# A hybrid decoder layer on one core: the first tile's projection in another order, with nine attention steps between its units

## The chip, the cores and the metric

The kernel runs on one core of a Trainium2 chip. The metric is the device time of one launch in microseconds. Engines are named TensorE (PE in the profile; PEld is its weight load), VectorE (DVE), ScalarE (ACT), GpSimd (POOL) and SyncE (SP); SP and ACT also issue plain DMAs, POOL issues the gathers.

## The reference

One decoder layer over 1024 positions of width 1024, in float32:

```
xn   = RMSNorm(x);  proj = xn @ w_in          # 1024 x 3072: q, k, v of 8 heads A, then of 4 heads B
A: q, k normed per head, partial rope; causal dilated windows (128,1), (512,4), (2048,16) mixed by their denominators
B: q, k normed per head, partial rope; two softmax maps, a = p0 - lambda * p1; a @ v
h = x + concat[headnorm(A), subln(B)] @ w_out
y = h + PEER(RMSNorm(h))                      # 8 heads: top 16 of 128 x 128 product keys;
                                              # sum over the 128 picks of gelu(u . xn) * gate * v
```

PEER fetches, for each of 1024 positions, 128 rows of `peer_u` and 128 rows of `peer_v`, 4 KB each: about 1.07 GB in all.

## The kernel before

The 1024 positions are 8 tiles of 128. The program is written out by hand, engine by engine, and each engine runs its own list in order; semaphores join them. All lists are made by one double loop: stages e from -1 to 8, and in a stage the slots s (18 in stage -1, 64 in a full one). Every operation is put at a place (stage, slot), and in a slot each engine has a fixed order of what it does. A slot has no length in time: it only says what stands behind what on an engine.

Projection. `w_in` is cut into 12 chunks of 256 columns (4 heads of 64): four of queries, four of keys, four of values. A unit (`class Unit`) is one chunk for one tile: 16 matmuls into a PSUM bank (`project`, L859). In the slot of the unit ScalarE sums the squares of the four heads and takes the root (`square_unit`, L1132 and L1136); in the next slot VectorE takes the reciprocal and ScalarE copies the scaled unit out (`keep_unit`, L1148; for values a plain copy, L1142); in the next VectorE rotates it (`rotate_unit`); in the third slot after the unit TensorE turns it (`turn_unit`, L874, two transposes) and ScalarE copies the turned pair into QT or KT (`keep_turn`, L1163). Tile 0's 12 units stand in slots 3 to 14 of stage -1, in the order of `EARLY_ORDER`: all queries, all keys, all values. The chunks come through a ring of five buffers (`load_w_in`, L611). Units of tiles 1 and 2 follow in stage 0, those of tiles 3 to 7 in stages 1 and 2.

In stage -1, x of tiles 1 and 2 is normed as well (`norm_x`, L1114 to L1119 on ScalarE), turned by TensorE (`turn_x`, L827, eight transposes into the two banks of `pT`) and copied out by VectorE (`keep_xT`, L1301).

Attention. Tile t's step k (k from 0 to 58) stands in slot `slot_of(t, k)` of stage t; for tile 0 that is slot k + 5 of stage 0. Steps 0 to 15 each make one map's scores (`scores`, L903), mask and find the row maximum on VectorE (`attention`, L1364), and exponentiate on ScalarE (`exp_scores`, L1192); the weights of map k-1 are turned by TensorE (`turn_p`, L919, into `pT`), copied out by ScalarE (`keep_pT`, L1201), and multiplied with the values in the step after (`times_v`, L937). Steps 18 to 26 norm the result, multiply by `w_out` (`out_proj`, L962) and norm again; the later steps make the PEER queries and select the picks. Before the change no step of tile 0 starts until the last of its 12 units is kept.

PEER. When a head's picks are known, GpSimd issues one gather for 128 rows of `peer_u` (L766) and later of `peer_v` (L777), through rings of five and six buffers; VectorE multiplies and sums the u rows (L1551), ScalarE makes the selecting weights, TensorE adds the v rows (L1031). The gathers of tile t run beside the attention of tile t+1.

On ScalarE, in a slot: `exp_scores`, `keep_unit` of the last slot's unit, `keep_pT`, `square_unit` of this slot's unit, `keep_turn` of the unit three slots back, `norm_x`. Lambda's exponential (`exp_lam`, L1127) stands at the end of slot 10 of stage -1. On TensorE, in a slot: scores, values product, unit, turned pair, turned weights, turned x.

## Time and profile before

| what | us |
|---|---|
| median of 3 runs (lowest, highest) | 3379.3 (3361.75, 3394.07) |
| profiled execution, its own time | 3383.15 |
| its span, first to last instruction | 3381.1 |
| busy in the span: PE / DVE / POOL / ACT | 2502.2 / 2129.7 / 2090.5 / 862.0 |
| mean granted TensorE clock | 0.85 of full speed |
| read from memory | 1197.10 MB, 356 GB/s over the span |

Times in the rows are microseconds from the first instruction; "[0.45 <-ACT big L1163]" at the end of a row is the idle time of that engine before it and what ended it. A matmul in float32 shows as two instructions. The clock column is the granted TensorE clock as a share of full speed.

### The profile page before, as it was taken

How to read it: one execution, taken by the hardware profiler on the slowest of the kernel's cores; microseconds unless marked ns; L12 is line 12 of the kernel's file. 1: busy time of each engine (PE TensorE's matmuls, PEld its weight loads, DVE VectorE, ACT ScalarE, POOL GpSimd, SP SyncE). 2: the span in 40 equal slices, each digit the busy share in tenths (PEclk: the TensorE clock that was granted, in tenths of full speed). 3: DMA queues.
4: the chain of work that ended last, by engine and by line, in shares of the span. 5: the costliest groups of instructions: out<-in, count | busy, mean ns of one | idle time of the engine just before them, and what ended most of it. 6: DMA issues, size and time to landing. Idle time of an engine off the chain costs nothing.

```text
span 3381.1 us, 33090 instructions
## 1 busy us (share of the span) xinstructions
PE 2502.2 (74%) x10304; PEld 1255.2 (37%) x10304; DVE 2129.7 (63%) x5664; ACT 862.0 (25%) x2635; POOL 2090.5 (62%) x2164
## 2 busy tenths in 40 slices
PE   8968888769888687658766687658777578765555
PEld 6754445435455233323333233323333133331111
DVE  2585557855579555885569655784658746596442
ACT  5334633125331231113211232112311123111111
POOL 0377666775667666666666656665666645666665
PEclk9988989989999788888888888888888788986777
DMA  9499999998999999999999999999899978999998
GB/s 307 174 342 379 346 371 392 401 363 305 377 379 376 401 358 373 406 374 355 331 393 389 360 337 353 405 368 331 312 377 406 360 271 312 385 400 354 368 370 318
DMA packets 382029, 1207.21 MB, mean 357 GB/s; under 512 B 43424, under 2 KB 84384, under 8 KB 381856
## 3 DMA queue, kind: packets, MB, share of 16 engines
q0 software_dynamic: 294912, 1073.87, 83.8%
q1 hardware_dynamic: 82528, 130.84, 10.8%
q8 instruction: 83, 1.36, 0.2%
q10 hardware_dynamic: 4416, 0.40, 0.1%
q14 instruction: 90, 0.74, 0.1%
HBM read 1197.10 MB, written 7.86 MB: 356 GB/s over the span
## 4 chain that ended last, share of the span: by engine, by line
PE 36%; DVE 17%; issue 16%; POOL 11%; DMA 9%; another core or an unknown queue 6%; ACT 4%; SPq 0%; DVEq 0%; ACTq 0%; POOLq 0%
PE psum L1031 15%; DVE big L1551 7%; PE psum L859 6%; POOL big L777 5%; POOL big L766 5%; DMA big<-in_peer_v,big 5%; PE psum L903 4%; PE psum L937 3%; DMA big<-in_peer_u,big 3%; PE psum L962 3%; PE psum L996 2%; PE psum L919 1%; DVE big L1364 1%; DVE big L1482 1%
## 5 line engine op out<-in xcount | busy, mean ns | idle before, releaser
L1031 PE MATMUL psum<-big 128*64 128x512 f32 x4096 | 1250.3, 739 | 543.2 <-issue 532.2
L777 POOL DMA_INDIRECT big<-in_peer_v,big x1024 | 1009.3, 986 | 603.1 <-issue 268.3
L766 POOL DMA_INDIRECT big<-in_peer_u,big x1024 | 1035.0, 1011 | 536.0 <-issue 311.9
L1551 DVE CUSTOM_DVE_ANT_0 big<-big,psum 128x1024 f32<-128x1024 f32 x714 | 859.7, 1218 | 359.0 <-DMA big<-in_peer_u,big 287.0
L1031 PEld LDWEIGHTS psum<-big 128*64 128x64 f32 x4096 | 317.0, 160 | 1200.3 <-issue 1184.8
L1177 ACT ACTIVATE big<-big 128x64 f32<-128x64 f32 x1024 | 296.7, 341 | 893.8 <-PE psum L1031 413.3
L1551 DVE CUSTOM_DVE_ANT_0 big<-big 128x1024 f32<-128x1024 f32 x310 | 375.2, 1226 | 80.1 <-DMA big<-in_peer_u,big 64.8
L1364 DVE CUSTOM_DVE_ANT_0 big<-psum,big 128x512 f32<-128x512 f32 (+3 forms) x192 | 110.7, 577 | 405.8 <-PE psum L903 203.9
L996 PEld LDWEIGHTS psum<-big 128*128 128x128 f32 x2048 | 254.7, 201 | 99.1 <-issue 84.4
L996 PE MATMUL psum<-big 128*128 128x128 f32 x2048 | 274.6, 289 | 18.9 <-ACT big L1245 11.9
L903 PE MATMUL psum<-KT,big 64*128 64x512 f32 (+3 forms) x384 | 193.8, 589 | 64.2 <-issue 43.0
L937 PE MATMUL psum<-V,big 128*128 128x64 f32 (+1 forms) x864 | 152.4, 336 | 81.3 <-ACT big L1201 44.7
L937 PEld LDWEIGHTS psum<-V,big 128*128 128x128 f32 x864 | 134.9, 240 | 143.7 <-ACT big L1201 75.3
L1201 ACT ACTIVATE big<-psum 128x128 f32<-128x128 f32 (+7 forms) x96 | 62.5, 651 | 431.6 <-remote 186.0
L1192 ACT ACTIVATE big<-big 128x128 f32<-128x128 f32 (+7 forms) x128 | 99.2, 775 | 197.4 <-issue 100.7
L859 PE MATMUL psum<-big,KT 128*128 128x256 f32 x576 | 137.7, 395 | 6.5 <-ACT V L1142 3.7
L859 PE MATMUL psum<-big 128*128 128x256 f32 x560 | 135.6, 397 | 0.0
L962 PE MATMUL psum<-big 128*128 128x512 f32 x256 | 124.8, 632 | 12.8 <-issue 10.4
L903 PEld LDWEIGHTS psum<-KT,big 64*128 64x128 f32 x384 | 63.3, 207 | 184.9 <-issue 149.9
L859 PEld LDWEIGHTS psum<-big 128*128 128x128 f32 x560 | 107.6, 198 | 51.2 <-issue 37.3
L859 PEld LDWEIGHTS psum<-big,KT 128*128 128x128 f32 x576 | 112.0, 199 | 29.7 <-issue 13.9
L1318 DVE RECIPROCAL big<-big 128x4 f32<-128x4 f32 x64 | 11.2, 175 | 164.9 <-ACT big L1136 118.7
(141 smaller groups left out, 2128.1 us busy)
## 6 DMA issues: line engine op xcount, KB each, us to landing
big<-in_w_peer_q SPq DMA_DIRECT2D x104, 512.0 KB
big<-in_w_in SPq DMA_DIRECT2D x24, 1024.0 KB, 11.8
big<-in_peer_u,big POOLq DMA_INDIRECT x1024
big<-in_peer_v,big POOLq DMA_INDIRECT x1024
big<-in_w_out SPq DMA_DIRECT2D x2, 4096.0 KB, 23.2
big<-in_w_out SPq DMA_DIRECT2D x16, 512.0 KB
big<-in_w_in SPq DMA_DIRECT2D x28, 256.0 KB
V<-in_w_in SPq DMA_DIRECT2D x20, 256.0 KB
```

What stands on the lines that cost most here:

```text
L766: nc.gpsimd.indirect_dma_start(out=u_ring[:, g % RU, :], out_offset=None, in_=peer_u, in_offset=bass.IndirectOffsetOnAxis(ap=idx[:, t % 2, ...
L777: nc.gpsimd.indirect_dma_start(out=v_ring[:, g % RV, :], out_offset=None, in_=peer_v, in_offset=bass.IndirectOffsetOnAxis(ap=idx_v[:, t % ...
L859: last = nc.tensor.matmul(bank[:, 0:CUT], xnT(u.tile)[:, k, :], w, start=(k == 0), stop=(k == KC - 1), skip_group_check=True)
L903: nc.tensor.matmul(score_bank(t, m, c), QT[half, pair, :], KT[half, pair, n:n + w], start=True, stop=True)\
L937: last = nc.tensor.matmul(dst, turned[:, k, :], V[:, k, c0:c0 + w], start=(k == 0), stop=(k == t))
L962: last = nc.tensor.matmul(out_bank(t, n), turned[:, k, :], w[:, n * COLS:(n + 1) * COLS], start=(k == 0), stop=(k == KC - 1))
L996: last = nc.tensor.matmul(pT[:, j % 2, i * P:(i + 1) * P], w[:, k, i * P:(i + 1) * P], turned[:, 2 * part_ + k, :], start=(kp == 0 and i = ...
L1031: last = nc.tensor.matmul(pAcc[half_rows(c), n, :], sel[:, (g + c) % RD, :], v_ring[:, (g + c) % RV, n * COLS:(n + 1) * COLS], start=False ...
L1177: e.activation(sel[:, g % RD, :], folded, ACT.Copy, scale=act[:, t % 2, c, q:q + 1])\
L1192: e.activation(row_, row_, ACT.Exp, bias=neg_max[:, m:m + 1], scale=-1.0, accum_out=den[:, m:m + 1]).then_inc(p_ready.sem, 1)
L1364: v.tensor_tensor_reduce(out=S[:, buf, n0:n1], in0=src, in1=mask[:, SEQ - reach(t) + n0:SEQ - reach(t) + n1], scale=-SCALE, scalar=neg_max ...
L1551: v.tensor_tensor_reduce(out=row_, in0=row_, in1=hn_ps if g >= MOVE_PICK else hn[:, hn_buf(t), :], scale=1.0, scalar=0.0, op0=ALU.mult, op ...
```

## The change

The order of tile 0's chunks becomes query, key, value for the first group of four heads, then for the second, and so on. Steps 0 to 8 of tile 0's attention are put into slots 9 to 17 of stage -1 (`WOVEN`, `step_place`, `step_at`); step 9 and on stay in stage 0. The waits of `scores` and `times_v` for tile 0 are now for the chunk that the map needs. In stage -1 the turned pairs no longer use bank `pO_b` but the second bank of `pT` ("T"), which turned x and turned weights use as well, so `turn_x`, `turn_unit` and `turn_p` get waits for one another's copies (`counts`). From the seventh unit on only the two `pAcc` banks take units. On SP's queue the constants (masks, gains, iota) go from slot 10 to slot 2, two of the three chunks for tiles 1 and 2 go from slot 12 to the start of stage 0, and there the load of `w_out` stands first.

```diff
-EARLY_ORDER = Q_CHUNKS + K_CHUNKS + V_CHUNKS
+MID_ORDER = Q_CHUNKS + K_CHUNKS + V_CHUNKS
+EARLY_ORDER = tuple(c[i] for i in range(4) for c in (Q_CHUNKS, K_CHUNKS, V_CHUNKS))
...
-LOAD_CHUNKS = EARLY_ORDER + EARLY_ORDER + LATE_ORDER
+LOAD_CHUNKS = EARLY_ORDER + MID_ORDER + LATE_ORDER
...
+WOVEN = (9, 10, 11, 12, 13, 14, 15, 16, 17)
...
+def step_place(t, k):
+
+    return lin(-1, WOVEN[k]) if t == 0 and k < len(WOVEN) else lin(t, slot_of(t, k))
...
-        self.turn_bank = "S" if e > 0 and s + 3 < OFFSET + 20 else "O"
+        self.turn_bank = "T" if e < 0 else "S" if e > 0 and s + 3 < OFFSET + 20 else "O"
...
-            self.bank = (("acc", 0), ("acc", 1), ("O", 0))[n % 3]
+            self.bank = (("acc", 0), ("acc", 1), ("O", 0))[n % 3] if n < 6 else ("acc", n % 2)
...
-def step_at(t, s):
-
-    for k in range(SLOTS - OFFSET):
-        if slot_of(t, k) == s:
+def step_at(e, s):
+
+    if e < 0:
+        return WOVEN.index(s) if s in WOVEN else None
+    for k in range(len(WOVEN) if e == 0 else 0, SLOTS - OFFSET):
+        if slot_of(e, k) == s:
             return k
...
-            return pS[:, 1, :] if u.turn_bank == "S" else pO_b
+            return {"S": pS[:, 1, :], "T": pT[:, 1, :], "O": pO_b}[u.turn_bank]
...
                     if e < 0 and s == 12:
-                        for l in range(MID_LOAD, MID_LOAD + RY):
-                            load_w_mid(l)
+                        load_w_mid(MID_LOAD)
...
-                    if e < 0 and s == 10:
+                    if e < 0 and s == 2:
                         load_consts()
                     if e == 0 and s == 0:
+                        load_w_out_first()
+                        load_x2(0)
+                        for l in range(MID_LOAD + 1, MID_LOAD + RY):
+                            load_w_mid(l)
                         for m in range(RW):
                             load_w(m)
-                        load_x2(0)
-                        load_w_out_first()
...
+            counts = {"x": 0, "p": 0, "unit": 0}
+
             def turn_x(t):
+                if t < EARLY and counts["unit"]:
+                    pe.wait_ge(turn_kept, counts["unit"])
+                if t < EARLY and counts["p"]:
+                    pe.wait_ge(pT_ready.sem, counts["p"])
+                counts["x"] += 1
...
                 if u.turn:
                     pe.wait_ge(turn_kept, u.turn)
-                else:
-                    pe.wait_ge(keys_kept, 2)
+                if u.turn_bank == "T":
+                    pe.wait_ge(xnT_ready, counts["x"])
+                counts["unit"] += 1
...
             def scores(t, m, c):
-                if m == 0 and c == 0:
+                if t == 0:
+                    if m % 4 == 0:
+                        pe.wait_ge(turn_kept, chunk_unit(0, K_CHUNKS[m // 4]).turn + 1)
+                    if m == 0:
+                        pe.wait_ge(keys_kept, 2)
+                    if m > 1:
+                        pe.wait_ge(s_masked, m - 1)
+                elif m == 0 and c == 0:
                     pe.wait_ge(turn_kept, turns_of(t))
...
+                if t == 0:
+                    pe.wait_ge(xnT_ready, counts["x"])
+                    counts["p"] += 1
                 if a:
                     pe.wait_ge(pT_ready.sem, pT_ready.at(t, a))
...
             def times_v(t, a):
                 pe.wait_ge(pT_ready.sem, pT_ready.at(t, a + 1))
+                if t == 0 and a in (0, 4, 8, 10):
+                    chunk = V_CHUNKS[a // 4 if a < HEADS_A else 2 + (a - HEADS_A) // 2]
+                    pe.wait_ge(proj_kept, chunk_unit(0, chunk).n + 1)
+                elif a == 0:
+                    pe.wait_ge(proj_kept, products_of(t))
                 if a == 0:
-                    pe.wait_ge(proj_kept, products_of(t))
                     bank_free(t, 2, ("O", 0), ("O", 1))
```

`bank_free` works with `step_place` instead of `slot_of`; on ScalarE and VectorE the step of a slot comes from the new `step_at`. Nothing else differs.

## Rows read from the trace of the kernel before

**Rows 1.** The page's queues: name, kind, packets, MB, share of 16 engines' span

```profile
q0 software_dynamic: 294912, 1073.87, 83.8%
```

**Rows 2.** Windows: length, busy us (x instructions) by engine, granted clock, DMA share, GB/s

```profile
63.20:69.00 5.80, 4.46 (x26) 3.06 (x25) 1.71 (x12) 3.72 (x16) 0.00 (x0) 0.99 1.06 381
...
97.70:112.00 14.30, 14.24 (x36) 6.48 (x37) 0.01 (x1) 0.77 (x2) 2.01 (x7) 1.00 0.20 67
...
700.00:3380.00 2680.00, 1922.62 (x7652) 875.54 (x7652) 1693.05 (x4325) 602.04 (x1651) 1692.70 (x1730) 0.84 0.96 362
```

**Rows 3.** Timeline of TensorE, projection: start, length, engine, line, operation, count, idle before

```profile
34.20 3.62 PE L859 MATMUL psum<-big,KT 128*128 128x256 f32 x16
...
55.10 1.04 PE L827 MATMUL psum<-ident,V 128*128 128x128 f32 x8
55.98 3.62 PE L859 MATMUL psum<-big,KT 128*128 128x256 f32 x16
59.44 0.38 PE L874 MATMUL psum<-ident,big 128*128 128x128 f32 x2
```

**Rows 4.** Timeline of TensorE, attention steps of tile 0

```profile
66.53 0.43 PE L937 MATMUL psum<-V,big 128*128 128x64 f32 x2 [0.16 <-ACT big L1201]
...
72.24 0.79 PE L903 MATMUL psum<-KT,big 64*128 64x128 f32 x2
...
86.06 0.80 PE L937 MATMUL psum<-V,big 128*128 128x128 f32 x2 [0.37 <-ACT big L1201]
```

**Rows 5.** Timeline of ScalarE, projection and first attention steps

```profile
26.14 0.22 ACT L1132 ACTIVATE big<-psum 128x64 f32<-128x64 f32 x1 [1.01 <-PE psum L859]
...
27.11 0.30 ACT L1136 ACTIVATE big<-big 128x4 f32<-128x4 f32 x1
...
36.72 1.05 ACT L1114 ACTIVATE KT<-V 128x1024 f32<-128x1024 f32 x1
...
38.42 1.15 ACT L1119 ACTIVATE V<-V,big 128x1024 f32<-128x1024 f32 x1 [0.23 <-DVE big L1297]
...
42.45 0.93 ACT L1148 ACTIVATE big<-psum,big 128x64 f32<-128x64 f32 x4 [0.65 <-PE psum L874]
...
44.44 0.36 ACT L1163 ACTIVATE big<-psum 128x256 f32<-128x256 f32 x1
...
52.12 1.28 ACT L1127 ACT_TABLE_LOAD   x1
...
64.16 0.40 ACT L1192 ACTIVATE big<-big 128x128 f32<-128x128 f32 x1 [0.47 <-DVE big L1364]
64.47 0.19 ACT L1192 ACTIVATION_READ_ACCUMULATOR big<-big 128x1 f32 x1
...
66.23 0.26 ACT L1201 ACTIVATE big<-psum 128x128 f32<-128x128 f32 x1
```

**Rows 6.** A table load between squares and root in stage 0; all on that line

```profile
192.24 1.28 ACT L1136 ACT_TABLE_LOAD   x1
193.53 0.30 ACT L1136 ACTIVATE big<-big 128x4 f32<-128x4 f32 x1
...
L1136 ACT ACT_TABLE_LOAD  x26: 1283/1283/1283, 192.2 to 1009.3; - x26
```

**Rows 7.** Chunk six, issued at 22.26: its landing; window after the constants' issue

```profile
DMA to landing us min/median/max: 11.7/11.7/11.7
...
50.20:53.07 2.87, 2.87 (x16) 2.56 (x15) 1.34 (x9) 2.59 (x5) 0.00 (x0) 1.00 0.49 94
```

**Rows 8.** Granted clock in two windows; TensorE's rows after an idle stretch

```profile
69.00:75.00 6.00, 6.00 (x21) 4.30 (x19) 1.20 (x8) 2.88 (x13) 0.00 (x0) 0.50 1.03 409
...
174.00:175.00 1.00, 0.00 (x0) 0.00 (x0) 1.00 (x3) 1.00 (x11) 0.50 (x1) 0.87 1.00 397
...
179.03 1.22 PE L1009 MATMUL psum<-keysT,big 128*128 128x128 f32 x4 [8.51 <-ACT big L1253]
180.04 6.06 PE L859 MATMUL psum<-big,KT 128*128 128x256 f32 x16
```

More of the change, by code:

```diff
@@ L138, with chunk_unit @@
 MOVE_PICK = PICKS * IN_PSUM + 2 * (SLOTS + OFFSET + 1 - ROWS_AT)
-def step_at(t, s):
-    for k in range(SLOTS - OFFSET):
-        if slot_of(t, k) == s:
-            return k
-    return None
+def step_at(e, s):
[3 more added lines that the diff above has]
+        if slot_of(e, k) == s:
+            return k
+    return None
+def chunk_unit(tile, chunk):
+    return next(u for u in UNITS if u.tile == tile and u.chunk == chunk)
 def x_at(e, s, back):
@@ L541, in stages @@
             for e in range(-1, LAST_STAGE + 1):
-                yield e, e if 0 <= e < TILES else None
+                yield e, max(e, 0) if e < TILES else None
         def slots(e):
@@ L878, in bank_free @@
             def bank_free(e, k, *banks):
-                s = slot_of(e, k)
-                done = [u.n for u in UNITS if u.bank in banks and u.slot < lin(e, s)]
+                place = step_place(e, k)
+                done = [u.n for u in UNITS if u.bank in banks and u.slot < place]
                 if done:
                     pe.wait_ge(proj_kept, max(done) + 1)
-                turns = [u.turn for u in UNITS if not u.is_v and u.slot + u.pause + 3 < lin(e, s)]
+                turns = [u.turn for u in UNITS if not u.is_v and u.slot + u.pause + 3 < place]
                 if ("O", 1) in banks and turns:
@@ L888, in scores @@
             def scores(t, m, c):
-                if m == 0 and c == 0:
-                    pe.wait_ge(turn_kept, turns_of(t))
-                    if t:
-                        pe.wait_ge(qt_loaded.sem, qt_loaded.at(t - 1, 1))
-                        pe.wait_ge(selected.sem, selected.at(t - 1, PH))
-                    else:
-                        pe.wait_ge(xnT_ready, EARLY)
-                        pe.wait_ge(keys_kept, 2)
-                elif t:
+                if t == 0:
[6 more added lines that the diff above has]
+                elif m == 0 and c == 0:
+                    pe.wait_ge(turn_kept, turns_of(t))
+                    pe.wait_ge(qt_loaded.sem, qt_loaded.at(t - 1, 1))
+                    pe.wait_ge(selected.sem, selected.at(t - 1, PH))
+                else:
                     pe.wait_ge(s_masked, part(t, m, c))
-                elif m > 1:
-                    pe.wait_ge(s_masked, m - 1)
                 pair, half = m // 2, slice(m % 2 * HD, (m % 2 + 1) * HD)
@@ L1070, in _ @@
                     re, r = rows_at(e, s)
-                    k = None if tf is None else step_at(tf, s)
+                    k = None if tf is None else step_at(e, s)
                     if e < 0 and s == 0:
@@ L1261, in _ @@
                             make_sel(g)
-                    k = None if tf is None else step_at(tf, s)
+                    k = None if tf is None else step_at(stage, s)
                     if k is not None:
@@ L1588, in _ @@
                         weigh(j)
-                    k = None if tf is None else step_at(tf, s)
+                    k = None if tf is None else step_at(e, s)
                     if k is not None:
```

## The prediction

> **What bounds the kernel now.** I read the page's queue table first: the gathers of expert rows (the software queue) take 83.8% of the span of 16 DMA engines [rows 1]. The windows by stage say where: from 700 us to the end the DMA engines are busy 0.96 of the time, but from 97.7 to 112 us only 0.20 [rows 2]. So the body is paced by gathers whose bytes the change doesn't touch, and the front end of tile 0, before the first gather can be told which rows to fetch, is a chain of single operations. A shift of that chain's end should move the whole run by as much; the change can be worth no more than that.
>
> In the chain, TensorE sets the pace of the projection: a unit of 16 matmuls takes 3.46 us (55.98 to 59.44), the pair of turns behind it 0.2, a turned x 0.9 [rows 3]. The sixth unit starts at 34.20 [rows 3]. The attention steps come after it, one at a time: the scores of step 8 start at 72.24, the last values product at 86.06 [rows 4]. A step is short on TensorE (a values product of 0.43) and waits for ScalarE's copy each time (0.16 ahead of that one) [rows 4].
>
> **The change, part by part.** Write U0 to U11 for the units in slots 3 to 14 and step k for slot 9+k, k from 0 to 8. From step 8 on all goes on as before, so I work out when the scores of step 8 start, on the axis of the trace of before.
>
> *Order of the chunks.* Same 12 units, same matmuls; U0 to U4 are still fed by the first five chunks, whose loads don't move. Cost nothing.
>
> *Constants moved up.* Masks, gains and iota now go out ahead of the sixth chunk on SP's queue. That chunk landed 11.7 us after its issue at 22.26, so at 33.96, and U5 started at 34.20: slack 0.24 [rows 3, 7]. The masks are 288 KB (128 partitions by 384 columns, 4 and 2 bytes), 0.8 us at 381 GB/s [rows 2]; the gains go element by element, and the stretch in which they ran, 50.20 to 53.07, had the DMA engines 0.49 busy at 94 GB/s: 1.4 us more [rows 7]. From nothing (other order on the queues) to 0.8+2.9; I take 2.4, less the slack, so U5 starts at 36.4 rather than 34.2.
>
> *Woven steps.* TensorE itself gets some 0.5 us a step, an estimate: the scores at 72.24 took 0.79 at half clock, the other two are shorter [rows 4, 8]. The price is on ScalarE, whose order in a slot is: exponential of step k, scaling copy of the last slot's unit (0.93), copy of the turned weights k-1 (0.26), squares and root of this slot's unit (0.97+0.30), copy of the turned pair (0.36), and for an x its norm (2.8, from 36.72 to 39.57) [rows 5]; an exponential with its accumulator read takes 0.50 [rows 5]. Roots and exponentials now alternate, and each change reloads a table, 1.28 [rows 5, 6]. Root chain in a slot: 0.97+1.28+0.30+0.36 = 2.9. The slots, one by one:
> - 9: U5 ends 39.9, scores 0, U6 40.1 to 43.6, turned pair 43.8. The turn of x 1 now waits for the pair's copy, since both use the same two banks: 43.6+2.9 = 46.5. Stall 2.7. Turned x at 47.4.
> - 10: U7 47.7 to 51.1, weights 0 turned at 51.7. ScalarE: 0.26+2.9. The values product of step 0 (first in slot 11) waits by its bank for that slot's pair copy: 54.9. Stall 3.2.
> - 11: U8 55.1 to 58.6, weights 1 at 59.0. ScalarE from 54.9: norm of x 2 2.8, table 1.28, exponential 0.50, scaling 0.93, copy 0.26: 60.7. Stall 1.7.
> - 12: U9 60.9 to 64.4, weights 2 at 64.9; x 2 waits for 0.26+2.9: 68.1. Stall 3.2. Turned at 69.0.
> - 13: U10 69.4 to 72.9, weights 3 at 73.5; copy 73.8. Stall 0.3.
> - 14: U11 74.0 to 77.5, weights 4 at 77.8. ScalarE from 73.8: 2.9+1.28+0.50+0.93+0.26: 79.7. Stall 1.9.
> - 15 and 16 hold no unit; a step each at about 1.0, so scores 8 start at about 81.7.
>
> The stalls sum to 13.0. Against 72.24 the chain is 9.5 us later. Unknown are the waits between engines that I set at 0.05 to 0.2 each. Without any stall and with the constants hidden it would be 81.7-13.0-2.2 = 66.5, 5.7 earlier; that is the lower end.
>
> The row on the table load decides much here: the load at 192.24 lasts 1.28 us and the root follows at 193.53 with no idle time between them [rows 6]. The Trainium skill (ScalarE: Activation LUTs, What ACT_TABLE_LOAD costs) puts a switch at about 2.66 us, the load and a drain of 1.38; six of the switches stand in the stalls above, so by the page the chain would be some 8 us later still. The trace shows no drain, so I keep 1.28.
>
> *Loads of stage 0.* SP's first entry is now the 4 MB for the output projection, which waits for U11 (77.5); 0.5 MB of x, two chunks of 1 MB and four of 0.5 MB queue behind it. 8.5 MB at 381 GB/s is 22 us [rows 2]: all there by 100, the 4 MB by 88. The rest of the attention, whose last values product moves from 86.06 to about 95.6, hides the 4 MB; without that cover the output projection would wait for what they are late. Cost nothing. Nothing is added to GpSimd's queue.
>
> *Sum.* Profiled execution 3383.15 (span 3381.1 and 2.05 around it) + 9.5 = 3392.7. The median of the runs shown, 3379.3, is 3.9 below that execution, so for a median 3379.3+9.5 = 3389.
>
> **The rivals.**
> - The clock falls as well. Before, in the thin stretch after 63.2 us it went from 0.99 to 0.50 [rows 2, 8]. A unit begun at the low level (1.2 GHz) took 6.06 instead of 3.62 us, after TensorE had been idle 8.5 [rows 8]. If the stalls lower it for U7 to U11, 5 x 2.44 = 12.2 more: 21.7 later, 3401. It counts as slower by over 1% (34 us) only from ten units at the low level, 24.4, so U12 to U16 behind the attention would have to be caught too. Against it: in the stretch of 8.5 idle the clock was still mostly high at 174 to 175, some four us in [rows 8], and no stall above passes 3.2. The Trainium skill (TensorE: Matmul & The Clock Gate, HAM oscillation) says that bursts of matmuls with waits between them can each start at the low clock; on the fall itself the trace agrees, on units with short waits between no row here decides.
> - A switch of tables costs more than its load. If each of the six switches in the stalls lost a second 1.28, that is 7.7 more: 17.2 later, 3396. Against it: no idle time stands behind the load at 192.24 [rows 6]. The page named above would have it so.
> - The weaving pays. If the stalls together stay under 13.0-9.5 = 3.5 us the change breaks even; with none and the constants hidden it is 5.7 earlier: 3374. For it: nine steps of latency move under dense matmuls. Against: it needs ScalarE to run without the alternation of tables, and on the root's line alone the trace of before has 26 such loads, each 1.28 [rows 6].
> - The shift is swallowed. If the gathers' pace in the body were set by something that doesn't move, the time would stay 3379. Against: the DMA engines stand nearly idle before the picks of tile 0 (0.20), so nothing is stored up there [rows 2].
>
> **How the numbers follow.** Chances: forecast 0.60 (3389), clock as well 0.13 (3401), dearer switches 0.04 (3396), weaving pays 0.10 (3374), swallowed 0.13 (3379). The runs of before spread by 16 us to each side, so a median of a few may be 8 or so off. A range from 3366 to 3408 leaves out about 2 in 10 at most. A measurement of this kernel can tell about 1%, 34 us, from no change. All five centres lie inside 3345.5 to 3413; only the upper tail of the clock case and stray medians lie beyond: faster 0.03, same 0.91, slower 0.06.
>
> **What would show it.** In the changed profile: table loads in alternation on the root's and the exponential's lines between 40 and 80 us, some eight more than before; TensorE waiting 2.5 to 3.3 us ahead of both turns of x and of the first values product, for the copy of a turned pair; U5 waiting for its chunk; scores of step 8 at 80 to 84 us; the last values product at about 95.6; the rest shifted by the same 9 to 10. I am wrong if the scores of step 8 stand ahead of 72, if no table loads stand between the units, or if the body's length changes by more than the front's.

## The result: ten microseconds later, by waits where they were expected

| | before | after |
|---|---|---|
| median, 20 runs each | 3377.46 us | 3387.76 us |
| lowest and highest | 3361.75 to 3394.51 | 3375.0 to 3407.0 |
| ratio after/before | | 1.0041, 95% interval 1.0025 to 1.0057 |
| profiled execution | 3383.15 us (span 3381.1) | 3380.17 us (span 3378.4) |
| last values product of tile 0 starts | 86.06 us [rows 4] | 96.24 us |
| first gather of the `u` rows | 143.88 us | 154.03 us |
| table loads on ScalarE up to 100 us | 3 | 11 |

The kernel became 0.41% slower: 13.9 us by the ratio, 10.3 by the difference of the medians, against 9.5 in the forecast. This is inside the 1% that was called no change. The two profiled executions taken alone say the opposite (3380.17 against 3383.15): executions of one kernel lie over 30 us apart, so the shift has to be read inside the front end.

TensorE's timeline of the changed kernel, every row of the woven stretch that waited over 1 us, with the eighth unit, the scores of step 8 and the last values product (start and length in us; idle time ahead of the row and what ended it in brackets; L880 units, L848 turned x, L926 scores, L967 values products, L1193 the copy of a turned pair, L1231 the copy of turned weights):

```profile
36.03 3.69 PE L880 MATMUL psum<-big,KT 128*128 128x256 f32 x16 [2.42 <-issue]
46.69 1.10 PE L848 MATMUL psum<-ident,V 128*128 128x128 f32 x8 [2.68 <-ACT big L1193]
48.13 5.41 PE L880 MATMUL psum<-big,KT 128*128 128x256 f32 x16
57.02 0.41 PE L967 MATMUL psum<-V,big 128*128 128x64 f32 x2 [2.74 <-ACT KT L1193]
62.56 0.43 PE L967 MATMUL psum<-V,big 128*128 128x64 f32 x2 [1.10 <-ACT big L1231]
69.90 1.09 PE L848 MATMUL psum<-ident,V 128*128 128x128 f32 x8 [3.07 <-ACT big L1193]
81.47 0.43 PE L967 MATMUL psum<-V,big 128*128 128x64 f32 x2 [1.02 <-ACT big L1231]
83.37 0.49 PE L926 MATMUL psum<-KT,big 64*128 64x128 f32 x2
...
96.24 0.79 PE L967 MATMUL psum<-V,big 128*128 128x128 f32 x2 [0.37 <-ACT big L1231]
```

The fifth unit used to be followed by the sixth without a gap at 34.20 [rows 3]; now TensorE waits 2.42 for chunk six. Both later turns of x and the first values product wait 2.7 to 3.1 for the copy of a turned pair. The unit at 48.13 takes 5.41 instead of some 3.67: the granted clock fell in it (windows in the last section).

ScalarE's timeline behind the first of these waits (L1166 the root of a unit's norm, L1222 an exponential):

```profile
44.77 1.28 ACT L1166 ACT_TABLE_LOAD   x1
46.07 0.30 ACT L1166 ACTIVATE big<-big 128x4 f32<-128x4 f32 x1
46.27 0.36 ACT L1193 ACTIVATE big<-psum 128x256 f32<-128x256 f32 x1
46.65 1.28 ACT L1222 ACT_TABLE_LOAD   x1
49.80 0.40 ACT L1222 ACTIVATE big<-big 128x128 f32<-128x128 f32 x1 [1.87 <-DVE big L1394]
```

Table load, root, copy, and only then the turn of x at 46.69. The load at 46.65 costs nothing, though: it is done before the exponential's own wait of 1.87 for the scores ends. The same holds for the load at 69.86, ahead of a wait of 1.73. A load in front of a root, whose input is there, is paid in full, as the run without roots shows below.

The first gather, and the windows behind it (start and end, length, busy us and instructions of PE, PEld, DVE, ACT and POOL, granted clock, DMA share, GB/s), first of the changed kernel:

```profile
154.03 1.11 POOL L780 DMA_INDIRECT big<-in_peer_u,big  x1 [0.39 <-issue]
...
153.00:238.00 85.00, 58.25 (x334) 52.02 (x332) 76.47 (x236) 31.33 (x152) 64.33 (x97) 0.87 0.93 342
238.00:310.00 72.00, 62.51 (x262) 37.61 (x262) 45.17 (x119) 22.89 (x64) 51.85 (x59) 0.94 0.99 365
```

and of the kernel before, ten us earlier:

```profile
143.00:228.00 85.00, 58.10 (x333) 51.89 (x331) 77.15 (x236) 31.59 (x153) 64.62 (x96) 0.87 0.93 342
228.00:300.00 72.00, 62.54 (x262) 37.62 (x262) 45.13 (x119) 22.90 (x64) 51.93 (x59) 0.94 0.99 366
```

The body is the same, 10.15 us later. From the last values product to the first gather it is 57.79 us after and 57.82 before, so nothing was given back or added on the way, and the later loads of stage 0 were hidden.

### The profile page after: what moved, and what is told of

It reads as the page before. It is cut to its first block, busy times and chain, and to the rows that moved or that the text cites. A ratio compares the mean times of both kernels' runs of the same rounds, so it can differ in the third digit from the quotient of the medians.

```text
span 3378.4 us, 33104 instructions
## 1 busy us (share of the span) xinstructions
PE 2493.1 (74%) x10304; PEld 1246.5 (37%) x10304; DVE 2130.3 (63%) x5664; ACT 868.9 (26%) x2643; POOL 2088.4 (62%) x2164
## 3 DMA queue, kind: packets, MB, share of 16 engines
q8 instruction: 84, 1.38, 0.2%
## 4 chain that ended last, share of the span: by engine, by line
PE 33%; DVE 21%; issue 16%; POOL 11%; DMA 10%; another core or an unknown queue 6%; ACT 4%; DVEq 0%; SPq 0%; POOLq 0%; ACTq 0%
PE psum L1061 14%; DVE big L1581 9%; PE psum L880 6%; POOL big L791 6%; POOL big L780 5%; DMA big<-in_peer_u,big 5%; DMA big<-in_peer_v,big 5%; PE psum L926 4%; PE psum L967 3%; PE psum L992 2%; PE psum L1026 2%; PE psum L945 1%; DVE big L1512 1%; DVE big L1504 1%
## 5 line engine op out<-in xcount | busy, mean ns | idle before, releaser
L926 PE MATMUL psum<-KT,big 64*128 64x512 f32 (+3 forms) x384 | 192.2, 583 | 52.9 <-issue 30.7
L967 PE MATMUL psum<-V,big 128*128 128x64 f32 (+1 forms) x864 | 145.8, 325 | 71.7 <-issue 34.6
L967 PEld LDWEIGHTS psum<-V,big 128*128 128x128 f32 x864 | 128.8, 230 | 133.6 <-issue 73.1
L1231 ACT ACTIVATE big<-psum 128x128 f32<-128x128 f32 (+7 forms) x96 | 62.5, 651 | 420.9 <-remote 173.2
L1222 ACT ACTIVATE big<-big 128x128 f32<-128x128 f32 (+7 forms) x128 | 99.1, 774 | 198.6 <-DVE big L1394 111.9
L880 PE MATMUL psum<-big,KT 128*128 128x256 f32 x576 | 139.9, 400 | 7.6 <-ACT V L1172 3.4
L880 PE MATMUL psum<-big 128*128 128x256 f32 x560 | 134.7, 395 | 0.0
L992 PE MATMUL psum<-big 128*128 128x512 f32 x256 | 121.5, 618 | 16.4 <-DVE big L1451 10.6
L926 PEld LDWEIGHTS psum<-KT,big 64*128 64x128 f32 x384 | 61.7, 201 | 173.7 <-issue 132.0
L880 PEld LDWEIGHTS psum<-big 128*128 128x128 f32 x560 | 106.9, 196 | 50.8 <-issue 37.0
L880 PEld LDWEIGHTS psum<-big,KT 128*128 128x128 f32 x576 | 113.2, 201 | 31.7 <-issue 15.6
```

The source lines that it names most:

```text
L880: last = nc.tensor.matmul(bank[:, 0:CUT], xnT(u.tile)[:, k, :], w, start=(k == 0), stop=(k == KC - 1), skip_group_check=True)
L926: nc.tensor.matmul(score_bank(t, m, c), QT[half, pair, :], KT[half, pair, n:n + w], start=True, stop=True)\
L967: last = nc.tensor.matmul(dst, turned[:, k, :], V[:, k, c0:c0 + w], start=(k == 0), stop=(k == t))
L992: last = nc.tensor.matmul(out_bank(t, n), turned[:, k, :], w[:, n * COLS:(n + 1) * COLS], start=(k == 0), stop=(k == KC - 1))
L1222: e.activation(row_, row_, ACT.Exp, bias=neg_max[:, m:m + 1], scale=-1.0, accum_out=den[:, m:m + 1]).then_inc(p_ready.sem, 1)
```

## The experiments

The measure in every run is the start of tile 0's last values product (86.06 before, 96.24 after), and what TensorE waited for ahead of it. It is read from one profiled execution of each kernel; two kernels went through a second one, which moved it by 2.3 and 3.9 us. Behind that stands the ratio of the times, which can't tell 5 us apart by itself. Line numbers in the rows shift with each edit; the tiles tell which operation it is.

| kernel | last values product | against 86.06 | time against before, 95% interval |
|---|---|---|---|
| changed kernel | 96.24 (second execution 98.49) | +10.2 | 1.0041 (1.0025 to 1.0057) |
| nothing woven | 98.42 | +12.4 | 1.0036 (1.0013 to 1.0060) |
| roots left out | 89.39 | +3.3 | 1.0027 (1.0002 to 1.0052) |
| pairs in their old bank | 90.83 | +4.8 | 0.9998 (0.9972 to 1.0024) |
| two masks only moved up | 99.92 (second execution 96.06) | +13.9 | 1.0050 (1.0026 to 1.0075) |
| old kernel, new order | 86.45 | +0.4 | 1.0000 (0.9974 to 1.0027) |
| old kernel, constants moved up | 89.19 | +3.1 | 0.9995 (0.9968 to 1.0021) |
| nothing woven, pairs in old bank | 96.85 | +10.8 | 1.0047 (1.0017 to 1.0077) |
| the same, three banks for all units | 91.73 | +5.7 | 1.0016 (0.9986 to 1.0046) |
| inverse root on VectorE | 86.40 | +0.3 | 1.0003 (0.9975 to 1.0031) |
| the same, x normed earlier | 84.55 | -1.5 | 0.9975 (0.9955 to 0.9995) |

Over these eleven kernels the mean shift of the front is 5.8 us, and the mean change of the time is 0.17% of 3379 us, 5.8 too. That the two agree to the digit is chance, with intervals of some 8 us to each side for one kernel. But the four kernels whose front ends over 10 us later are also the four slowest, 0.36 to 0.50%, and the other seven lie between -0.25 and 0.27%: the front's shift goes through to the end.

### Order alone, within the changed kernel

```diff
-WOVEN = (9, 10, 11, 12, 13, 14, 15, 16, 17)
+WOVEN = ()
```

> The changed kernel with no step woven (the nine steps stand behind the units again); the new order of the chunks, the early constants and the shared banks stay. My theory (the loss comes from ScalarE's chain of squares, table load, root and copies once exponentials stand between roots): the only table switches between 40 and 80 us are the old ones; U5 still waits some 2 us for its chunk, each turn of x waits 1.6 us for the copy of the turned pair (squares 0.97, root 0.3, copy 0.36, no load), the last values product comes at 89.0 to 90.5 us, the run is 3 to 5 us above before. Rival (the order, the constants and the shared banks make the loss, the weaving is free): last values product at 95 to 97, 9 to 11 us above before.

Measured: 98.42, later than with the weaving. My expectation missed by eight us, and with it fell the reading that the woven steps were the loss and the rest of the change was free. Without a single woven step TensorE still waited 2.46 for chunk six, 1.40 and 2.68 ahead of the turns of x, and at a place that I had not looked at. TensorE's tenth unit, and what ScalarE did before it (L1144 and L1149 norm of x, L1157 lambda's exponential, L1178 a scaling copy):

```profile
57.02 3.69 PE L880 MATMUL psum<-big,KT 128*128 128x256 f32 x16 [3.10 <-ACT big L1178]
```

```profile
51.71 1.04 ACT L1144 ACTIVATE KT<-V 128x1024 f32<-128x1024 f32 x1
...
53.40 1.15 ACT L1149 ACTIVATE V<-V,big 128x1024 f32<-128x1024 f32 x1 [0.23 <-DVE big L1327]
54.56 1.28 ACT L1157 ACT_TABLE_LOAD   x1
...
55.97 0.91 ACT L1178 ACTIVATE big<-psum,big 128x64 f32<-128x64 f32 x4
```

The diff gives the units from the seventh on two banks instead of three, since the third goes to the values products. The tenth unit then needs the bank of the eighth, whose scaling copy stands on ScalarE behind the norm of x and lambda's table load.

The attention behind the units ran at the low level here, a step in 1.55. TensorE's scores of steps 7 and 8:

```profile
83.05 0.79 PE L926 MATMUL psum<-KT,big 64*128 64x128 f32 x2
...
84.60 0.79 PE L926 MATMUL psum<-KT,big 64*128 64x128 f32 x2
```

From 76.00 to 84.60 the granted clock was 0.50 in this run; among the units of the changed kernel, from 70.00 to 83.37, it was 1.00.

### No roots in the first tile

```diff
+                if u.place[0] < 0:
+                    e.activation(rms_u[:, u.turn % 2], mean_u[:, u.turn % 2], ACT.Copy).then_inc(unit_root, 1)
+                    return
```

(and the same for the norms of the three tiles of x: a copy stands where the root was, so the table changes once, ahead of the first exponential, and not again before the last values product).

> The changed kernel with the roots of stage -1 left out (a plain copy in the place of each root, so the units and x are scaled by the wrong factor; the instruction count stays), so that no table switch stands between the units. My theory: the six switches of 1.28 us in TensorE's stalls go, 7.7 us, and with them the low clock in U7 (1.8 us): stalls ahead of the turns of x and of the first values product fall from 2.7 to 3.1 to some 1.4 to 1.9, last values product at 86.5 to 89 us, the run 0 to 4 us above before. Rival (the waits come from the shared banks, whatever stands on ScalarE): the stalls stay above 2.4, last values product at 94 or later, the run 8 or more above before.

```profile
46.51 1.09 PE L848 MATMUL psum<-ident,V 128*128 128x128 f32 x8 [1.31 <-ACT big L1199]
53.78 0.41 PE L967 MATMUL psum<-V,big 128*128 128x64 f32 x2 [1.37 <-ACT KT L1199]
64.14 1.09 PE L848 MATMUL psum<-ident,V 128*128 128x128 f32 x8 [1.70 <-ACT big L1199]
```

These are TensorE's three waits for pair copies: 2.68, 2.74 and 3.07 became 1.31, 1.37 and 1.70, 1.37 less each, which is one table load and 0.09. The front is 6.85 earlier. Of this the three waits are 4.1; the waits of 1.10 and 1.02 for turned weights went as well but for 0.22, and the unit that ran slow in the changed kernel, 1.7, ran at full speed here; the sixth unit started 1.19 later than in the changed kernel. (89.39 is 0.39 outside what I had expected.) So on the path a switch costs its load of 1.28, no more: the rival of dearer switches falls.

### Turned pairs back in their own bank

```diff
-        self.turn_bank = "T" if e < 0 else "S" if e > 0 and s + 3 < OFFSET + 20 else "O"
+        self.turn_bank = "S" if e > 0 and s + 3 < OFFSET + 20 else "O"
```

with it goes the wait of a turned x for the last pair's copy; the values products of the ninth head wait for the pairs instead of those of the first.

> The changed kernel with the turned pairs of stage -1 back in the bank pO_b, so that a turned x doesn't wait for their copy, and the values product of step 0 doesn't wait for that bank (the wait stands at the ninth head instead). Tables still alternate. Bank theory: the stalls at the first turn of x (2.7), the first values product (2.7) and the second turn of x (3.1) go, 8.5 us: last values product at 87 to 88, no new wait. My theory: ScalarE's own work with the switches is longer than a slot of TensorE, so a part comes back as a wait for the copy of turned weights, 4 to 5 us ahead of the second values product: last values product at 89 to 92, 3 to 6 us above before in time.

The waits for pair copies are gone (0.37 is left ahead of the second later turn of x, for turned weights), and one wait, the one expected, grew from 1.10 to 3.85 and took part of the gain. TensorE's second values product and the tenth unit:

```profile
58.58 0.43 PE L967 MATMUL psum<-V,big 128*128 128x64 f32 x2 [3.85 <-ACT big L1231]
58.85 5.36 PE L878 MATMUL psum<-big,KT 128*128 128x256 f32 x16
```

The three waits removed were 8.5 us; 5.4 of it arrived. The time can't be told from that of before. So the two things that make the waits, the shared banks and the switches of tables, are two prices of one chain: taking away either shortens each wait for a pair copy.

### Two of the six constants, not all six, ahead of chunk six

```diff
                     if e < 0 and s == 2:
-                        load_consts()
+                        load_masks()
+                    if e < 0 and s == 10:
+                        load_consts()
```

(`load_masks` issues the two masks, `load_consts` the other four.)

> The changed kernel with only the two masks early; gains and iota go back to slot 10 of SP's list. My theory: the sixth chunk is held up by the masks alone, 0.8 us less the slack of 0.24: U5 waits 0.6 us or so instead of 2.4, everything behind it moves by 1.8 us, last values product at 94 to 95, the run 7 to 9 above before. Rival (the small transfers cost nothing, the masks' bytes hold up the chunk): U5 still waits 2 us or more, last values product at 96. Second rival (a later wait takes the gain): U5 early, last values product still at 96.

The wait ahead of the sixth unit fell from 2.42 to 0.53, as expected: it is the four small transfers (16 KB in all) that are dear, not the masks' bytes. But the last values product came at 99.92, later than with all six and than each of the three expectations. TensorE's sixth unit, turns of x and the unit behind the first:

```profile
34.53 3.69 PE L885 MATMUL psum<-big,KT 128*128 128x256 f32 x16 [0.53 <-issue]
...
45.19 1.97 PE L853 MATMUL psum<-ident,V 128*128 128x128 f32 x8 [2.68 <-ACT big L1198]
47.81 5.65 PE L885 MATMUL psum<-big,KT 128*128 128x256 f32 x16
...
69.81 1.97 PE L853 MATMUL psum<-ident,V 128*128 128x128 f32 x8 [3.06 <-ACT big L1198]
```

The waits are those of the changed kernel; the work behind them ran at the low level of the clock (a turned x takes 1.04 to 1.10 otherwise). Whether the earlier start brings this about or the execution was only unlucky, one execution can't say, so the kernel went through a second one, unaltered (3396.59 us; a single time gives no ratio).

> The version in which only the two masks stand ahead of chunk six, unaltered, one more execution, because its first one lost the 1.9 us that it had gained ahead of the sixth unit to stretches at the low clock. My theory (these stretches differ between executions): the waits come out within 0.5 us of the first time (0.53, 2.68 and 3.06 ahead of the sixth unit and the turns of x), the units at the low clock are other ones or none, last values product between 93 and 98. Rival (an earlier start brings the same low clock each time): turns of x at 1.97 each again, last values product at 99.4 to 100.4.

The waits were 0.42, 2.68 and 3.07; the first turn of x again took 1.97 and the unit behind it 5.57, the second turn only 1.10; the last values product came at 96.06. The slow stretch behind the first wait came both times, the one behind the second once, so neither expectation was met whole.

### The changed kernel once more

> The changed kernel, unaltered, one more execution. My theory (the waits are the kernel's own, the low clock behind them differs from one execution to the next): the five waits ahead of the sixth unit, the two turns of x and the first two values products come out within 0.5 us of 2.42, 2.68, 3.07, 2.74 and 1.10; the seventh unit's time is anything between 3.7 and 5.7; last values product between 94.4 (no unit at the low clock) and 100. Rival (a wait of that length at that place brings the low clock every time): the eighth unit at 5.2 to 5.6 again and last values product within 0.5 of 96.24.

TensorE's rows at the same five places and the units behind them:

```profile
45.83 1.10 PE L848 MATMUL psum<-ident,V 128*128 128x128 f32 x8 [2.68 <-ACT big L1193]
47.37 5.26 PE L880 MATMUL psum<-big,KT 128*128 128x256 f32 x16
56.12 0.41 PE L967 MATMUL psum<-V,big 128*128 128x64 f32 x2 [2.74 <-ACT KT L1193]
56.36 5.36 PE L880 MATMUL psum<-big,KT 128*128 128x256 f32 x16
...
62.19 0.43 PE L967 MATMUL psum<-V,big 128*128 128x64 f32 x2
...
69.53 1.09 PE L848 MATMUL psum<-ident,V 128*128 128x128 f32 x8 [3.06 <-ACT big L1193]
71.44 5.15 PE L880 MATMUL psum<-big,KT 128*128 128x256 f32 x16
```

The execution took 3402.03 us. The waits of 2.68, 2.74 and 3.06 are the same to 0.01 us; chunk six cost 2.06 here. The clock is not the same: three units at 5.15 to 5.36 where the first execution had one at 5.41. The second values product, which had waited 1.10, waits no more, because the slow unit ahead of it gave ScalarE the time. The last values product stands at 98.49, 2.25 later than in the first execution of the same kernel, though the sixth unit started 1.12 earlier. So the stalls belong to the kernel, but for the one of 1.10. What the clock adds does not: from the sixth unit to the last values product it was 60.2 us in the first execution and 63.6 in the second.

It also limits the first experiment: at 98.42, unwoven, against 96.24 and 98.49 woven, no gain or loss by the weaving can be told. The unwoven execution had no unit at the low clock. With the units of the two woven ones put at 3.67 (1.74 less in the first; 1.59, 1.69 and 1.48 less, and 1.10 of wait back, in the second), they would stand at 94.5 and 94.8, an estimate. From the start of the sixth unit, which differs for reasons ahead of the weaving, that is 58.5 and 59.9 us against 61.5 unwoven: by this estimate the weaving gains 1.6 to 3.0 us. This is not at equal clock throughout: five steps of the unwoven attention took 1.55 each, where four at the high level took 1.04 on the mean in the kernel before (64.97 to 69.13). The difference, 2.6 us, is about all that the weaving gains, so by these rows it gains by what the clock was under the steps; no run holds the clock fixed, so this isn't shown.

### The parts alone, in the old kernel

```diff
-EARLY_ORDER = Q_CHUNKS + K_CHUNKS + V_CHUNKS
+EARLY_ORDER = tuple(c[i] for i in range(4) for c in (Q_CHUNKS, K_CHUNKS, V_CHUNKS))
```

> The kernel before with one edit: the first tile's chunks are loaded and projected in the order query, key, value by groups of heads. Nothing is woven, the constants stay where they were, the turned pairs stay in the bank of the old kernel. My theory (the order alone costs TensorE little; what costs is the company it has in the changed kernel: the constants ahead of chunk six, the banks shared with the turned pairs, the two banks left from unit six on): the last values product ends its stage at 85.5 to 87 (before: 86.06), the first u gather starts within 1.5 us of 143.88, two more table loads because the roots of the last two normalized units come after the exponential of lambda, and the total is within 0.2% of before. Rival (the order itself loses: a normalized unit's scaling copy is now never far from the next, and the roots that follow lambda's exponential pay table loads on the path): last values product at 92 or later, first gather at 149 or later, total 0.15 to 0.35% slower.

Measured 86.45 and a ratio of 1.0000: the order costs 0.4 us by itself, 1.0 when counted from the sixth unit, which started 0.6 earlier. Two more table loads came, as expected, at the root behind lambda's exponential (L1137) and at the first exponential of the attention (L1193):

```profile
53.30 1.28 ACT L1137 ACT_TABLE_LOAD   x1
...
62.23 1.28 ACT L1193 ACT_TABLE_LOAD   x1
```

With three banks for the units and a bank of its own for the pairs they are hidden but for that 1.0 at most.

```diff
-                    if e < 0 and s == 10:
+                    if e < 0 and s == 2:
                         load_consts()
```

> The kernel before with one edit: the six constants of the masks are issued by the sync queue at slot 2, ahead of chunk six, as in the changed kernel. My theory (a delay ahead of unit five is passed on whole): TensorE waits 2.0 to 2.5 ahead of the sixth unit (before: none, it starts at 34.20), the last values product of the stage starts at 88.0 to 88.5, the first u gather at 145.7 to 146.5, total plus 2 us (0.06%), too little to tell from no change by the times. Rival (the clock takes the delay up or adds to it, as it did in the run where only two of the six were moved): last values product outside 87.5 to 89, at 84 to 87 (swallowed) or 90 and later (a low-clock stretch in the units).

TensorE's sixth unit:

```profile
37.23 3.69 PE L859 MATMUL psum<-big,KT 128*128 128x256 f32 x16 [2.24 <-issue]
```

The sixth unit waited 2.24 (my forecast of the change had 2.2). The last values product came at 89.19, 3.1 later and 0.7 beyond the band that theory gave; 0.6 of it was there ahead of the wait, since the unit before it started at 31.15 instead of 30.53. No unit of tile 0 ran at the low clock. From the sixth unit to the last values product it is 51.96 us, against 51.86 before: the delay is passed on. The first gather came 4.3 later (148.19, expected 145.7 to 146.5), and the two units right behind the attention took 9.63 instead of 8.44.

### The parts together, without the weaving

The first experiment's kernel with the pairs in their old bank (the edit of the third experiment):

> The changed kernel with nothing woven (as the first unwoven run) and the turned pairs back in the bank that they had before, so that turning x no longer waits for the copies of pairs. Two banks for the units from the seventh on stay as in the changed kernel. My theory (two separate costs in the unwoven kernel: the shared bank of the turned pairs, and the two banks for units): the waits of 1.4 and 2.7 ahead of the two later turns of x fall under 0.5, the wait of 3.1 for a scaling copy ahead of the tenth unit stays at 2 or more, last values product at 93.5 to 95.5 (unwoven before: 98.42; changed kernel: 96.24). Rival (the shared bank was all of it, and the scaling copy comes in time once the turns are early): wait ahead of the tenth unit under 1, last values product at 91 or earlier. Second rival (the two banks are all of it): the gain of the turns turns into a longer wait there, last values product at 96.5 or later.

```profile
36.28 8.57 PE L878 MATMUL psum<-big,KT 128*128 128x256 f32 x32 [2.76 <-issue]
...
56.20 5.38 PE L878 MATMUL psum<-big,KT 128*128 128x256 f32 x16 [3.12 <-ACT big L1178]
```

The waits of 1.40 and 2.68 ahead of the turns of x went, the 3.12 for the scaling copy stayed, as my theory had it. But the last values product came at 96.85, not 93.5 to 95.5: the unit behind that wait ran at 5.38 and the two at 36.28 took 8.57 instead of the 7.14 that two took in the first experiment, some 3.1 us of low clock. (96.85 is in the band of the second rival, but its mechanism, a longer wait there, did not come.) Then with a third bank:

```diff
-            self.bank = (("acc", 0), ("acc", 1), ("O", 0))[n % 3] if n < 6 else ("acc", n % 2)
+            self.bank = (("acc", 0), ("acc", 1), ("O", 0))[n % 3]
```

> The unwoven kernel with the turned pairs in the bank that they had before, and with three banks for all twelve units instead of two from the seventh on. What is left of the change is the order of the chunks and the constants ahead of chunk six. My theory (the wait of 3.1 for a scaling copy ahead of the tenth unit comes from the two banks): that wait falls under 0.6, the low-clock stretch behind it goes, the only wait over 1.5 ahead of the scores is the one for chunk six (2.2 to 2.8), last values product at 88.5 to 91 (with two banks: 96.85; the old kernel with the constants alone: 89.19), total within 0.2% of before. Rival (the scaling copy comes late in this order whatever the banks, since the roots behind lambda's exponential hold ScalarE): a wait of 2 or more stays between the ninth unit and the scores, last values product at 94 or later.

The wait of 3.12 is gone and so is the low clock in that unit; 91.73, 5.1 earlier, 0.7 later than the band I gave. What is left against the old kernel is the constants (2.64 of wait) and low clock behind them (8.79 for two units, 1.65 more than 7.14, and more in the attention). So in the unwoven kernel three parts of the change cost something: by their waits the shared bank 4.1, the two banks for the units 3.1 and the constants 2.5 to 2.8. Which weighs most at the last values product one execution each can't say, since the low clock was another in each of the three.

### A version against both

The woven order, the pairs in their old bank, only the masks ahead of chunk six, and the inverse roots of the first tile on VectorE, so that ScalarE keeps one table from the start of the stage to its end:

```diff
+            def inverse_root(y, mean):
...
+                st(v.tensor_scalar(m, mean, EPS, None, ALU.add))
+                st(v.tensor_scalar(a.bitcast(U32), m.bitcast(U32), 1, None, ALU.logical_shift_right))
+                st(v.tensor_scalar(y.bitcast(U32), a.bitcast(U32), -1.0, float(0x5f3759df), ALU.mult, ALU.add))
+                for i in range(2):
+                    st(v.tensor_tensor(a, y, y, ALU.mult))
+                    st(v.scalar_tensor_tensor(a, a, -0.5, m, ALU.mult, ALU.mult))
+                    last = v.scalar_tensor_tensor(y, a, 1.5, y, ALU.add, ALU.mult)
```

> A version meant to beat both: the woven order of the changed kernel, with the inverse root of the first tile's norms worked out on VectorE (a guess from the bits and two Newton steps) so that ScalarE stays with one table through the stage, the turned pairs in the bank that they had before, and only the two masks ahead of chunk six. My theory (the weaving itself gains a few us once tables, shared bank and constants no longer stand in its way): last values product at 82 to 86, first u gather at 140 to 144 (before: 86.06 and 143.88), total between 4 us faster and 1 us slower than before, at least 6 us faster than the changed kernel. Rival (VectorE's extra operations, some eight small ones for each normalized unit, put the weights and pairs later and TensorE waits for them instead): waits for VectorE of more than 1.5 ahead of values products or scaling copies, last values product at 89 or later. Second rival (the attention among the units waits for its own softmax chain whatever the tables do): the wait of 3.9 ahead of the second values product stays, and last values product is at 88 or later.

The last values product came at 86.40: of the three expectations none was met in full. The waits for pair copies and the tables were gone, but the second values product still waited, and TensorE paid for it twice:

```profile
54.50 0.43 PE L974 MATMUL psum<-V,big 128*128 128x64 f32 x2 [2.44 <-ACT big L1241]
54.78 5.36 PE L885 MATMUL psum<-big,KT 128*128 128x256 f32 x16
```

ScalarE's order says why: the norm of the third tile of x (48.45 to 52.6, with VectorE's root between) stands ahead of the second step's exponential at 52.58. So the next edit moved the norms up:

```diff
-X_PLACES = ((-1, 0), (-1, 7), (-1, 10), (0, 63), (1, 0), (1, 1), (1, 2), (1, 3))
+X_PLACES = ((-1, 0), (-1, 6), (-1, 8), (0, 63), (1, 0), (1, 1), (1, 2), (1, 3))
```

> The version with the inverse root on VectorE, with one edit more: the second and third tiles of x are normalized at slots 6 and 8 instead of 7 and 10, so that the third tile's squares, root and scaling (1.2, 1.7 and 1.2 us) no longer stand ahead of the second step's exponential on ScalarE. My theory: the wait of 2.44 ahead of the second values product falls under 1, the low clock in the unit behind it goes, last values product at 82 to 84.5 (86.40 without this edit, 86.06 in the kernel before), first u gather at 140 to 142.5, total 0 to 6 us less than before, which the times may not tell from no change. Rival (the work of norming comes to stand ahead of an earlier step's softmax instead): a wait of 2 or more ahead of the first values product or ahead of a turn, last values product at 86 or later.

```profile
49.90 1.09 PE L853 MATMUL psum<-ident,V 128*128 128x128 f32 x8 [1.45 <-ACT big L1241]
...
84.55 0.79 PE L974 MATMUL psum<-V,big 128*128 128x128 f32 x2 [0.37 <-ACT big L1241]
```

The 2.44 is gone, no unit of tile 0 runs at the low clock, and the largest wait left in the stretch is 1.45; 84.55 is 0.05 outside the band. The last values product is 1.5 earlier than in the kernel before and 11.7 earlier than in the changed one; the first gather 1.7 earlier (142.19). The time is 0.25% less than before, 8.4 us, with an interval from 0.05 to 0.45%: the version beats the old kernel, narrowly, and the changed one, whose interval lies apart (0.25 to 0.57% more than before). Only 1.7 us of the 8.4 are located in the front; whether the rest is chance in twelve runs or a gain in the body wasn't settled.

## Why the prediction was right, and where a step of it was not

- **Pass-through.** Right. The body's two windows and the 57.8 us from the last values product to the first gather did not change, and over the eleven kernels the time moved with the front. The rival of a swallowed shift falls.
- **Constants, 2.2.** Right in size: 2.42 and 2.06 of wait in the changed kernel, 2.24 in the old kernel with this part alone. The two masks account for 0.5 of it, as their term had it (0.8 less the slack). The 2.4 was taken between 0 and 3.7; its two terms, 0.8 and 1.4, add up to 2.2.
- **Stalls, 13.0.** Place and releaser right, size 2.4 too large: 2.7, 3.2, 1.7, 3.2, 0.3 and 1.9 were forecast, and 2.68, 2.74, 1.10, 3.07, none and 1.02 measured, 10.6. ScalarE's chains were as worked out: from the pair copy's end at 56.78 to the second turned weights at 62.51 it took 5.73, the forecast had 5.8.
- **TensorE's own work for a woven step, 0.5.** Mis-sized, and this is where part of the stalls went. Once scores, turned weights and values product stand together, a step takes 0.91 (rows below). The sixth unit started 0.4 earlier than forecast, the stalls were 2.4 less, the low clock cost 1.7 that the sum did not have, and yet the scores of step 8 stand at 83.37 instead of 81.7; so TensorE's own work was 2.7 more than the sum gave it, some 0.5 of it in the units (3.50 to 3.62 up to the next row) and the turns of x (1.03), the rest in the steps. It ran while ScalarE was busy with its chain, so by this reckoning most of it came out of the stalls. The attention behind, 12.87 from there to the last values product against 13.82 before, gave 1.0 back, since its first rows ran at a higher clock (0.49 for the scores instead of 0.79 [rows 4]); in the second execution, where those scores took 0.79, it was 13.82 again. The end, 96.24 against 95.6, is thus close by luck, because the low clock and the higher clock later nearly cancel in this execution; the second ended at 98.49.

  TensorE's timeline of one such step (L945 turned weights), from 75.34 to the next unit at 76.25:

```profile
75.34 0.27 PE L945 MATMUL psum<-ident,big 128*128 128x128 f32 x1
75.54 0.48 PE L926 MATMUL psum<-KT,big 64*128 64x128 f32 x2
75.98 0.43 PE L967 MATMUL psum<-V,big 128*128 128x64 f32 x2
76.25 3.67 PE L880 MATMUL psum<-big,KT 128*128 128x256 f32 x16
```

- **Order, nothing.** Right within 1.0 us as far as it goes, but the step was too narrow. That part of the diff also takes the third bank from the units and the separate bank from the pairs, which I costed only as waits of woven steps. Unwoven, they and the constants together cost as much as the whole change: 98.42, and 96.85 with the pairs in a bank of their own. The weaving was not the loss, and by estimate it gains 1.6 to 3.0; the bank that the pairs had to share cost the woven kernel 5.4, by one execution each.
- **The clock as a rival, 0.13.** Part of it came: one unit in one execution, three in the other, not five. Each cost 1.5 to 1.7, not the 2.44 of the unit in [rows 8], for the clock was high for more of the unit.
- **Dearer switches, 0.04.** Fell: each wait was 1.37 less when the switch was gone. The rule of the Trainium skill (ScalarE: Activation LUTs, What ACT_TABLE_LOAD costs), a load with a drain of 1.38, is not borne out here: the load at 44.77 ends at 46.05 and the root starts at 46.07.
- **Weaving pays, 0.10.** Not as built. The rival named its own condition, that ScalarE must be free of the alternation of tables. The last version shows the condition met, with a bank of their own for the pairs, only the masks early and earlier norms: the front ends 1.5 ahead of the old kernel, where the rival had 5.7.

## What to carry to other kernels

When steps of the next stage are woven between the units of this one, count what they take from it besides time: here the bank that two kinds of transposes came to share cost 5.4 us, more than the steps gained by estimate. Look on the strictly ordered engine for two functions that need different tables and would come to alternate, and give one of them to another engine or keep them apart; here a table load ahead of an operation that waited anyway was free, and one ahead of a root that others waited for was not. Try each part of such a change alone in the old kernel, and read the shift at one fixed instruction of the front end, where 2 us can be seen that the total time hides; but read it in more than one execution, since here the clock alone moved it by 2 to 4 us.

## What the runs showed of the hardware

The granted clock fell after TensorE's waits of two to three us in some executions and not in others, of the same kernel. Windows of the changed kernel behind a wait of 2.68, first over the turn of x and the scores, then over the slow unit (columns as above):

```profile
46.69:48.13 1.44, 1.44 (x10) 1.15 (x11) 0.31 (x1) 1.25 (x1) 0.00 (x0) 1.00 1.09 348
48.13:50.00 1.87, 1.87 (x6) 1.51 (x6) 1.70 (x6) 0.20 (x1) 0.00 (x0) 0.56 1.09 349
50.00:53.37 3.37, 3.37 (x13) 2.77 (x12) 0.00 (x0) 1.11 (x6) 0.00 (x0) 0.74 1.09 348
```

and of the version with the two masks, over the turn of x and the unit, up to 51 us:

```profile
45.19:51.00 5.81, 5.81 (x18) 4.63 (x19) 2.00 (x6) 2.55 (x7) 0.00 (x0) 0.50 1.04 313
```

The last row is the lower level throughout, 1.2 GHz, right from the start of work behind the wait. In the changed kernel the work behind the wait began at 2.4 GHz; the clock fell in the unit, was at the low level for part of it and then came back. I had argued from an idle time of 8.5 us [rows 8] that waits of three would leave the clock alone. They do not always: of the eleven executions with a wait of two us or more in this stretch, eight had a unit or a turn of x that was slowed behind one, and three had none, with waits up to 3.10. The Trainium skill (TensorE: Matmul & The Clock Gate, HAM oscillation) says that bursts of matmuls with waits between them can each start at the low clock. The version with the two masks did so, 0.50 from 45.19 on; in the changed kernel the first rows behind the wait still ran at 1.00, and the fall came after them.
